# A decoder step on one core: constants and tokens ahead of eight modulation slabs, sixteen slabs between the projections' halves

## The chip, the core and the metric

The kernel runs on one NeuronCore of one Trainium2 chip. The number that counts is the device time of one execution in microseconds, the median of three runs.

## What is computed

One layer of a decoder, for 256 prompt tokens and 32 sample tokens (8 sequences of 4), so 288 rows of 1024. The part that matters here is its beginning:

```python
mod = silu(c) @ w_ada + b_ada            # 9 rows of c, w_ada is 1024 x 6144, six parts of 1024
sh1, sc1, ga1, sh2, sc2, ga2 = split(mod, 6)
h = rms_norm(x, g_norm1) * (1.0 + sc1) + sh1
p = h @ w_in                             # q_sb, k_sb, v_sb, q_mb, k_mb, v_mb (512 columns each), two gates
q_mb = rope(rms_norm(heads(q_mb), q_norm_g), pos)
k_mb = rope(rms_norm(heads(k_mb), k_norm_g), pos)
# then two attentions over prompt and paged caches, branch merge, output projection,
# second norm with sh2 and sc2, and a mixture of 32 experts, top 4
```

Only sh1 and sc1, the first third of `mod`, are needed for h. The second third (ga1, sh2) and the last third (sc2, ga2) are first used after the attention.

## The kernel before

Everything is written by hand, one block of instructions for each engine, with semaphores between them. Weights up to the output projection come through `ring`, four slots of 1 MB in SBUF. The list `stream` sets the order of the chunks. SyncE (SP) issues chunk n as soon as chunk n-4 is used; TensorE counts `used`. A chunk of `w_ada` is a slab (c, k): the third c (2048 columns) for 128 of the 1024 rows. There are 24 slabs. A chunk of `w_in` is a half: 512 columns for four of the eight row tiles. The six projections stand in the order PROJ: Q_MB, K_MB, V_SB, V_MB, Q_SB, K_SB (`at` = 0 to 5), two halves each. I call the halves of the first four W0 to W7. Each half is used in two quarters of 256 rows, counted 0 to 23 over all six: W0 is quarters 0 and 1, Q_SB takes 16 to 19, K_SB 20 to 23.

`AHEAD` slabs (12, all of the first third and half of the second) stand in front of W0 in the stream, and `BETWEEN` (2) behind each half, until all 24 are placed: they stand behind W0 to W5. The list `beside` tells TensorE which slabs to multiply behind which half.

How a half is used: ScalarE rounds each quarter of 256 rows to a high part (`mix_highs`, L801), GpSimd subtracts to get the low part (`mix_lows`, L646), and TensorE multiplies three products of high and low parts. Three places hold such quarters, so the rounding of quarter h waits until quarter h-3 is used. The first four projections have the tokens on the output's partitions (`natural`, banks 0 to 2 or 4 to 6 in turn), the last two have the columns there (`turned`, four banks: 4 to 7 for Q_SB, 0 to 3 for K_SB).

The start of TensorE (L1665 to L1720): it turns c once constants are there, turns biases and gains, multiplies slabs (0, 0) and (0, 1), turns the tokens (`turn_tokens`, L1679) when x is there, multiplies slabs (0, 2) to (0, 5), sums the squares of the rows (`sum_squares`, in front of slab (0, 6)), multiplies (0, 6) and (0, 7), turns the first third (`turn_modulation(0)`), and goes on with (1, 0) to (1, 3). ScalarE copies the accumulated third out of bank 3 (`copy_modulation`, L808) before TensorE may turn it or accumulate the next one there.

VectorE (L1153 to L1247): `norm(0)` takes the root, waits for the first third (`modulation(0)`, L1171), forms `gs` (`scaled_gain`, L1177), then for each half of the rows multiplies by the root (L1191), scales and shifts (L1196, four instructions; L1199, L1200 for the sample rows). ScalarE rounds that half of the rows (L814), VectorE takes its low part (L1204). After that come two passes, r = 0 for Q_MB and r = 1 for K_MB: squares and their sums (L1219, L1220), a wait for ScalarE's root (`head_rstd`, L819, in ScalarE's list behind the rounding of W5's and of W7's quarters), then norm and rotation (L1231 to L1244, three token tiles). Pass r ends with `nat_ready` and `modulation(1 + r)`, which adds the bias to the next third and raises `mod_ready`.

Waits of TensorE between projections: `proj_free` (ScalarE has copied an earlier projection out), at Q_SB `mod_ready` 2 and at K_SB `mod_ready` 3, because the turned thirds lie in bank 7 and bank 3:

```python
            if at == 4:
                pe.wait_ge(mod_ready, 2)
            if at == 5:
                pe.wait_ge(mod_ready, 3)
```

GpSimd's list around there: subtractions up to quarter 19, nine DMA issues that clear `choice_rows` (L627), a wait for pass r = 1 (`nat_ready` 2), the stores of the keys (L650, L651), subtractions of quarters 20 to 23, further stores, and then its share of the cache pages. The ACT queue of the DMA carries c, constants, biases, gains and the tokens, in this order (L775 to L782); the SP queue starts with slab 0; the POOL queue has the page table, gains of the heads and the router's weights (L618 to L622).

## Time and profile before

| | |
|---|---|
| median of 3 runs | 1611.82 us (1611.12 to 1613.33) |
| span of the profiled execution | 1606.7 us, 5.1 us less than the median of the runs |
| first projection starts | 52.65 us |
| Q_SB and K_SB start | 142.15 and 158.41 us |
| TensorE busy | 1374.6 us, 86% of the span |
| DMA mean | 343 GB/s |

The span runs from the first to the last instruction of one execution; a run's time holds that and what lies around it, so the span is the measure inside the trace and the median the measure between kernels. The page gives no other time for its execution. Its busy shares are means over very different stretches: the experts fill the last two thirds of the span, the stretch of the change is the first 173 us. In a timeline the last column in brackets is the idle time of the engine ahead of the row and what ended it. Matmuls of L1663 are of many kinds, told apart by their tiles: `ring,small` is a slab, `WL,WH` a natural projection, `WH,WL` a turned one, `hT,cst` the sum of squares.

### The profile page before, as it was taken

The page shows a single profiled execution, that of the slowest core. Times are in us where ns is not written, and L with a number is a line of the kernel's source. Part 1 is how long each engine was busy: PE and PEld are TensorE (multiplying, and loading weights), DVE is VectorE, ACT ScalarE, POOL GpSimd, SP SyncE. Part 2 cuts the span into 40 slices and gives each one's busy share as a digit, 9 for nine tenths or more (in the row PEclk, how much of TensorE's full clock was granted, in tenths as well). Part 3 has the DMA queues.
Part 4 walks back from the last instruction along what each step waited for, and adds up shares of the span by engine and source line. Part 5 has one row for each costly group of instructions (what it writes and reads, how often), then busy time and mean ns, then how long its engine had stood idle before and what let it go on. Part 6 is the DMA issues. An engine that isn't in the chain of part 4 may idle for free.

```text
span 1606.7 us, 21436 instructions
## 1 busy us (share of the span) xinstructions
PE 1374.6 (86%) x8287; PEld 731.9 (46%) x8287; DVE 423.8 (26%) x808; ACT 286.8 (18%) x505; POOL 292.6 (18%) x291
## 2 busy tenths in 40 slices
PE   4798977787899668999999989999999999976565
PEld 2356753353699634443444434344443434433222
DVE  2257245543113342121100212021121212111233
ACT  1213444334244110111000101001011100000001
POOL 1337523231177020101011010101101000101000
PEclk9799988898999768999999999999998999988677
DMA  9676887685654727999999999999999999999993
GB/s 332 260 269 228 318 286 280 249 311 210 238 182 138 284 92 260 426 422 427 425 423 425 424 423 413 426 399 423 425 410 422 391 426 406 425 425 422 423 413 149
DMA packets 93257, 551.62 MB, mean 343 GB/s; under 512 B 12571, under 2 KB 12679, under 8 KB 56706
## 3 DMA queue, kind: packets, MB, share of 16 engines
q1 hardware_dynamic: 73936, 492.20, 75.9%
q0 software_dynamic: 17648, 50.30, 8.5%
q10 hardware_dynamic: 1570, 7.73, 1.3%
q8 instruction: 66, 1.08, 0.3%
q14 instruction: 37, 0.30, 0.1%
HBM read 540.35 MB, written 17.83 MB: 347 GB/s over the span
## 4 chain that ended last, share of the span: by engine, by line
PE 57%; DMA 30%; DVE 6%; ACT 3%; issue 2%; POOL 1%; ACTq 0%; SPq 0%; POOLq 0%; DVEq 0%
PE PS L1663 51%; DMA wide<-in_w_down 14%; DMA wide<-in_w_gu 9%; PE PS L1841 4%; DMA ring<-in_w_in 3%; DMA arena<-choice_rows 1%; DMA arena<-in_x_sample 1%; POOL WL L646 1%; DMA ring<-in_cache_sb_v 1%; DMA ring<-in_w_ada 1%; PE PS L2040 1%; PE PS L2021 0%; PE PS L1817 0%; ACT WL L801 0%; DVE arena L1540 0%
## 5 line engine op out<-in xcount | busy, mean ns | idle before, releaser
L1663 PE MATMUL PS<-wide,arena 128*32 128x256 f32 (+2 forms) x4416 | 789.2, 516 | 88.1 <-DMA wide<-in_w_gu 49.5
L1663 PEld LDWEIGHTS PS<-wide,arena 128*32 128x32 f32 (+2 forms) x4416 | 321.8, 143 | 528.8 <-issue 385.2
L646 POOL TENSOR_TENSOR WL<-ring,WL 128x1024 fp32r<-128x1024 f32 x48 | 119.3, 2498 | 129.7 <-ACT WL L801 129.6
L716 POOL DMA_INDIRECT choice_rows<-arena,rows_of x28 | 28.7, 1026 | 592.5 <-ACT arena L1067 374.0
L1663 PE MATMUL PS<-WH,WL 128*128 128x288 f32 x768 | 105.8, 298 | 7.9 <-POOL WL L646 3.2
L1663 PEld LDWEIGHTS PS<-WH,WL 128*128 128x128 f32 x768 | 103.9, 190 | 11.7 <-issue 5.1
L801 ACT ACTIVATE WL<-ring 128x1024 fp32r<-128x1024 f32 x56 | 58.2, 1055 | 148.1 <-DMA ring<-in_w_in 91.9
L1663 PE MATMUL PS<-WL,WH 128*128 128x512 f32 (+1 forms) x288 | 72.9, 414 | 10.5 <-DVE WH L1204 5.5
L1546 DVE TENSOR_SCALAR arena<-PS 128x256 f32<-128x256 f32 (+1 forms) x23 | 12.2, 529 | 260.4 <-PE PS L1663 260.1
L1075 ACT ACTIVATE arena<-arena 128x256 f32<-128x256 f32 (+1 forms) x23 | 11.5, 500 | 381.1 <-DVEq L1547 381.1
L1663 PE MATMUL PS<-ring,arena 128*32 128x512 f32 x256 | 63.2, 670 | 16.9 <-DMA ring<-in_cache_sb_v 14.0
L1841 PE MATMUL PS<-cst,ring 128*128 128x128 f32 x512 | 65.0, 283 | 13.4 <-ACT arena L894 5.6
L1524 DVE TENSOR_TENSOR arena<-PS,arena 128x512 f32<-128x512 f32 x9 | 6.2, 692 | 263.0 <-PE PS L1663 263.0
L1841 PEld LDWEIGHTS PS<-cst,ring 128*128 128x128 f32 x512 | 58.2, 145 | 32.1 <-issue 26.6
L1663 PEld LDWEIGHTS PS<-WL,WH 128*128 128x128 f32 (+1 forms) x288 | 48.8, 172 | 37.5 <-DVE WH L1204 7.3
L1050 ACT ACTIVATE arena<-arena 128x512 f32<-128x512 f32 x18 | 11.3, 630 | 300.4 <-DVEq L1526 287.8
L697 POOL PARTITION_BROADCAST arena<-arena x9 | 20.6, 2294 | 162.8 <-issue 162.8
L1663 PE MATMUL PS<-arena 128*32 128x32 f32 (+5 forms) x392 | 40.7, 405 | 9.7 <-ACT arena L920 6.1
L1507 DVE COPY small<-PS 128x1 f32<-128x1 f32 x32 | 5.1, 158 | 163.3 <-PE PS L1663 159.1
L707 POOL DMA_INDIRECT arena<-token_rows,rows_of x32 | 33.7, 1054 | 76.4 <-issue 40.9
L2040 PE MATMUL PS<-cst,arena 128*128 128x128 f32 x136 | 28.6, 332 | 16.7 <-DVE arena L1540 9.5
L1663 PEld LDWEIGHTS PS<-ring,arena 128*32 128x32 f32 x256 | 15.1, 121 | 58.4 <-issue 58.4
(280 smaller groups left out, 1145.7 us busy)
## 6 DMA issues: line engine op xcount, KB each, us to landing
wide<-in_w_gu SPq DMA_DIRECT2D x128, 2048.0 KB, 21.5
wide<-in_w_down SPq DMA_DIRECT2D x128, 1024.0 KB, 25.4
ring<-in_w_ada SPq DMA_DIRECT2D x24, 1024.0 KB, 6.8
ring<-in_w_in SPq DMA_DIRECT2D x20, 1024.0 KB, 8.1
ring<-in_cache_sb_k SPq DMA_DIRECT2D x32, 256.0 KB, 4.5
ring<-in_cache_sb_k POOLq DMA_DIRECT2D x32, 256.0 KB, 5.3
ring<-in_cache_sb_v SPq DMA_DIRECT2D x32, 256.0 KB, 4.1
ring<-in_cache_sb_v POOLq DMA_DIRECT2D x32, 256.0 KB, 4.9
```

The costliest lines, as they stand in the source:

```text
L646: pool.tensor_tensor(low, raw_half(h), high.bitcast(F32), ALU.subtract).then_inc(mix_low, 1)
L697: pool.partition_broadcast(bb, bgrow[0:1, :], P).then_inc(bb_ready, 1)
L707: pool.indirect_dma_start(XR[it % 2 if isinstance(it, int) else 0][:, 0:D // n], None, H2.rearrange("t (h n) -> (t h) n", h=n), bass.Indir ...
L716: pool.indirect_dma_start((Y4 if isinstance(it, int) else Y4_late).rearrange("t (h n) -> (t h) n", h=n), bass.IndirectOffsetOnAxis(ap=rows ...
L801: act.activation(mix_part(h)[0], raw_half(h), ACT.Copy).then_inc(mix_high, 1)
L1050: act.activation(e1, (g1, u1)[h], ACT.Sigmoid, scale=ALPHA).then_inc(e_ready, 1)
L1075: act.activation(e1[:, 0:FF // n], g1[:, 0:FF // n], ACT.Sigmoid, scale=ALPHA).then_inc(e_ready, 2)
L1524: ordered(0, TT(g1, PS[:, 0, :], bb[:, 0:512], ALU.add))
L1546: chain(TS(g, PS[:, 0, 0:w], LIMIT, None, ALU.min))
L1663: return T.matmul(out, lhsT, rhs, start=start, stop=stop, skip_group_check=True)
L1841: last = T.transpose(PS[:, key_bank(tp), p * P:(p + 1) * P], slot4(chunk)[:, pg, p * P:(p + 1) * P], ident)
L2040: last = T.transpose(PS[:, 2 + h, k * P:(k + 1) * P], cols[:, at % 2::2], ident)
```

## The change

The constants and the tokens are issued on SP's queue ahead of the stream, no longer on ACT's. `AHEAD` falls from 12 to 8, so only the first third stands in front of W0, and the other sixteen slabs stand behind W0 to W7. TensorE turns the tokens before it touches a slab, and sums the squares in front of slab (0, 3). VectorE multiplies all rows by the root before it waits for the first third. The copies of the second and last third on ScalarE move to behind K_MB and V_MB, there between the two pairs of quarters; the second third is turned behind V_SB, the last one within Q_SB, ahead of its third quarter. VectorE adds both of them, `modulation(1)` and `modulation(2)`, behind both passes.

```diff
-        AHEAD, BETWEEN = DT + DT // 2, 2
+        AHEAD, BETWEEN = DT, 2
...
         def _(sp):
+            sp.dma_start(cst[:, :], t["constants"]).then_inc(in_const, 16)
+            sp.dma_start(xn[:, 0:2, :], t["x_prompt"][0].rearrange("(a p) n -> p a n", p=P)).then_inc(in_x, 16)
+            sp.dma_start(xn[0:NSM, 2, :], t["x_sample"].rearrange("b t n -> (b t) n")).then_inc(in_x, 16)
             for n, item in enumerate(stream):
...
-            act.dma_start(cst[:, :], t["constants"]).then_inc(in_const, 16)
...
-            act.dma_start(xn[:, 0:2, :], t["x_prompt"][0].rearrange("(a p) n -> p a n", p=P)).then_inc(in_x, 16)
-            act.dma_start(xn[0:NSM, 2, :], t["x_sample"].rearrange("b t n -> (b t) n")).then_inc(in_x, 16)
...
                 last.then_inc(proj_free, 1)
-                if at in (0, 2):
-                    copy_modulation(1 + at // 2)
                 if at == 1:
                     head_rstd(0)
                 mix_highs(4 * at + 6, min(4 * at + 8, 24))
+                if at in (1, 3):
+                    copy_modulation((at + 1) // 2)
                 if at == 2:
                     head_rstd(1)
                 mix_highs(4 * at + 8, min(4 * at + 10, 24))
...
                 V.reciprocal(rst, rst).then_inc(ms_ready, 1)
+                dve.wait_ge(rstd_ready, k + 1)
+                chain(TT(hT[:, :, :], xT[:, :, :], rst.unsqueeze(1).to_broadcast([P, DT, NTOK]), ALU.mult))
                 if k == 0:
                     modulation(0)
                     scaled_gain(0)
-                dve.wait_ge(rstd_ready, k + 1)
                 for half in ((slice(0, 4), slice(4, DT)) if k == 0 else (slice(0, DT),)):
                     n = half.stop - half.start
-                    chain(TT(hT[:, half, :], xT[:, half, :], rst.unsqueeze(1).to_broadcast([P, n, NTOK]), ALU.mult))
...
                 dve.sem_inc(nat_ready, 1)
-                modulation(1 + r)
+            modulation(1)
+            modulation(2)
             scaled_gain(1)
...
-                if (c, k) == (0, 6):
+                if (c, k) == (0, 3):
                     sum_squares(0)
...
-            pe.wait_ge(set_copy, 1)
-            for k in range(2):
-                modulation(0, k)
             pe.wait_ge(in_x, 32)
             for n in range(6):
                 turn_tokens(n)
-            for k in range(2, DT):
+            pe.wait_ge(set_copy, 1)
+            for k in range(DT):
                 modulation(0, k)
             turn_modulation(0)
...
-                    turned(0, hP, proj_bank(at), DT)
+                    turned(0, hP, proj_bank(at), DT, lambda q: turn_modulation(2) if (at, q) == (4, 2) else None)
                 else:
                     natural(proj_bank(at), (beside[at, 0], beside[at, 1]))
-                if at in (1, 3):
-                    turn_modulation((at + 1) // 2)
+                if at == 2:
+                    turn_modulation(1)
```

## Rows read from the trace of the kernel before

**Rows 1.** The page: its head, and the chain that ended last, by line.
```profile
span 1606.7 us, 21436 instructions
...
PE PS L1663 51%; DMA wide<-in_w_down 14%; DMA wide<-in_w_gu 9%; PE PS L1841 4%; DMA ring<-in_w_in 3%; DMA arena<-choice_rows 1%; DMA arena<-in_x_sample 1%; POOL WL L646 1%; DMA ring<-in_cache_sb_v 1%; DMA ring<-in_w_ada 1%; PE PS L2040 1%; PE PS L2021 0%; PE PS L1817 0%; ACT WL L801 0%; DVE arena L1540 0%
```

**Rows 2.** Timeline of TensorE, first tokens: start us, us, engine, line, operation.
```profile
23.14 1.09 PE L1679 MATMUL PS<-cst,arena 128*128 128x128 f32 x8 [2.07 <-DMA arena<-in_x_sample]
```

**Rows 3.** Timeline of all engines, sum of squares to the first projection.
```profile
29.19 4.15 PE L1663 MATMUL PS<-hT,cst 128*128 128x288 f32 x16
...
35.22 1.05 PE L1663 MATMUL PS<-ring,small 128*9 128x512 f32 x8 [0.91 <-DMA ring<-in_w_ada]
...
38.14 0.23 DVE L1177 SCALAR_TENSOR_TENSOR gs<-modT,small 128x72 f32<-128x72 f32 x1 [0.15 <-DVE modT L1171]
...
47.88 2.00 ACT L801 ACTIVATE WL<-ring 128x1024 fp32r<-128x1024 f32 x2 [10.95 <-DMA ring<-in_w_in]
...
49.79 1.15 ACT L814 ACTIVATE WH<-hT 128x1152 fp32r<-128x1152 f32 x1
51.04 1.55 DVE L1204 TENSOR_TENSOR WH<-hT,WH 128x1152 fp32r<-128x1152 f32 x1 [8.06 <-ACT WH L814]
```

**Rows 4.** Timeline of TensorE, W0.
```profile
52.65 11.43 PE L1663 MATMUL PS<-WL,WH 128*128 128x512 f32 x36 [5.55 <-DVE WH L1204]
```

**Rows 5.** Timeline of TensorE and GpSimd, Q_SB to K_SB.
```profile
142.15 13.04 PE L1663 MATMUL PS<-WH,WL 128*128 128x288 f32 x96
...
149.67 4.94 POOL L627 DMA_DIRECT2D choice_rows<-arena  x9
...
158.41 14.30 PE L1663 MATMUL PS<-WH,WL 128*128 128x288 f32 x96 [3.21 <-POOL WL L646]
```

**Rows 6.** Windows of 10 us: busy time by engine, PEclk, DMA share, GB/s.
```profile
0.00:10.00 10.00, 0.00 (x0) 0.00 (x0) 1.70 (x2) 2.34 (x2) 4.46 (x10) 1.00 0.84 229
10.00:20.00 10.00, 4.04 (x25) 1.73 (x26) 0.52 (x3) 0.00 (x0) 0.00 (x0) 1.00 0.98 373
20.00:30.00 10.00, 7.93 (x67) 3.75 (x60) 2.88 (x6) 3.23 (x2) 0.00 (x0) 1.00 0.89 300
30.00:40.00 10.00, 7.06 (x42) 3.09 (x40) 4.51 (x6) 1.21 (x3) 0.00 (x0) 1.00 1.01 425
```

**Rows 7.** L1196 alone in the timeline, its durations min/median/max ns, GpSimd's first two subtractions.
```profile
39.80 1.38 DVE L1196 TENSOR_SCALAR hT<-hT,gs,modT 128x256 f32<-128x256 f32 x4
...
L1196 DVE TENSOR_SCALAR hT<-hT,gs,modT x4: 402/404/2449, 52.5 to 55.5; 128x256 f32<-128x256 f32 x4
...
49.02 5.79 POOL L646 TENSOR_TENSOR WL<-ring,WL 128x1024 fp32r<-128x1024 f32 x2 [43.35 <-ACT WL L801]
```

**Rows 8.** Timeline of ScalarE, TensorE and SP's queue, W5 to W7.
```profile
109.00 2.01 ACT L801 ACTIVATE WL<-ring 128x1024 fp32r<-128x1024 f32 x2 [7.01 <-DMA ring<-in_w_in]
...
110.64 1.90 PE L1663 MATMUL PS<-ring,small 128*9 128x512 f32 x16
...
112.60 29.75 SPq L541 DMA_DIRECT2D ring<-in_w_in  x6
...
121.37 2.00 ACT L801 ACTIVATE WL<-ring 128x1024 fp32r<-128x1024 f32 x2 [10.36 <-DMA ring<-in_w_in]
...
125.01 16.95 PE L1663 MATMUL PS<-WL,WH 128*128 128x512 f32 x72 [1.72 <-POOL WL L646]
```

**Rows 9.** Timeline of VectorE and ScalarE, the two passes.
```profile
102.02 2.88 DVE L1231 TENSOR_TENSOR arena<-arena,small 128x512 f32<-128x512 f32 x1 [16.56 <-ACT small L819]
...
119.69 0.31 DVE L1171 TENSOR_TENSOR modT<-PS,small 128x144 f32<-128x144 f32 x1
...
130.43 0.21 ACT L819 ACTIVATE small<-small 128x24 f32<-128x24 f32 x1
...
152.65 0.31 DVE L1171 TENSOR_TENSOR modT<-PS,small 128x144 f32<-128x144 f32 x1
```

**Rows 10.** Window of K_SB's first microseconds, columns as in rows 6.
```profile
158.00:160.00 2.00, 1.59 (x7) 1.63 (x8) 0.00 (x0) 0.00 (x0) 2.00 (x2) 0.50 1.03 346
```

## The prediction

> **What bounds the kernel now.** I read the page's chain first [rows 1]: matmuls (L1663) and the expert weights fill most of it, and the change touches neither the experts nor their loads. It sits in the first 173 us. From the last projection on, every step waits for the one before it, and the first expert weights are asked for only when the ring's last chunks are used. So a shift of the last projection's start (K_SB) reaches the end in full, and I count up to there. Then the timeline of the first stretch: the tokens land at 23 us [rows 2], the eighth slab (slab 7) is multiplied at 35.22 and the first half of projection weights, W0, is picked up at 47.88 [rows 3]. The first projection starts at S = 52.65 [rows 4]: it waits for W0, then for two roundings on ScalarE and for the high and low parts of the rows. From there the halves W0 to W7 of the four natural projections follow each other; Q_SB starts at 142.15, right behind them, and K_SB at 158.41 [rows 5]. The windows show the DMA at 425 GB/s only from 30 us on [rows 6].
>
> **Part 1, the loads.** No byte is added or removed: three issues move from the ACT queue to the head of SP's, so slab 0 now stands behind 1.8 MB there. Up to slab 7 that is 8.4 MB of slabs and 2.0 MB of others, 10.4 MB. Before, 11.2 MB had moved when slab 7 was used at 35.22 (2.29 + 3.73 + 3.00 and 2.2 of the fourth window [rows 6]), so a chunk is complete when some 0.8 MB of later ones have come with it. The window at 300 GB/s is the one in which TensorE held slabs 2 and 3 back until the tokens were there [rows 2, 6]. With the tokens first it goes: 6.0 MB by 20 us, the other 5.2 MB at 425 GB/s, which puts slab 7 at 32.2 us and W0 (1 MB more) at 34.7 instead of 47.88. Bounds: 31 us if the second window, too, runs at 425; 35 if the sum of squares, which now stands in front of slab 3 on TensorE, keeps slab 3's slot and with it slab 7's issue. I take 32.2: slabs 0 to 2 are there by 20 us, the sum takes some 4.15 us [rows 3], and slab 3's slot is free near 26, six microseconds ahead.
> The rows give 229 GB/s for the first ten microseconds [rows 6]. The Trainium skill (DMA: Bandwidth & Descriptors, Anatomy of one DMA) fits a transfer as about 2.0 us plus its bytes at 436 GB/s; by it slab 7 would land near 27 us, an estimate from that page, and the sum below would come out 5 us lower. The trace disagrees: 2.29 MB took ten microseconds, where the page's fit gives about 7.
>
> **Part 2, the start of the first projection.** From slab 7's multiplication to the end of the scaled gain it takes 38.37 - 35.22 = 3.15 us [rows 3], and still will. The multiplication of the rows by the root (L1191) moves ahead of that and is hidden: VectorE waits for slab 7 there. Then come four scale-and-shift instructions (L1196), 1.38 us when alone [rows 7], and two more of 0.3. But W0 is now only 2.5 us behind slab 7, so GpSimd's first two subtractions start 2.5 + 1.1 = 3.6 us after slab 7 (1.1 from 47.88 to 49.02 [rows 3, 7]), just as these four run. The rows show what happens then: one L1196 took 2.45 us instead of 0.40 while GpSimd subtracted, and between two subtractions one VectorE instruction gets through (5.79 us for the two [rows 7], with L1204 at 51.04 between them [rows 3]). So two of the four pass, the third waits for subtraction one (6.3 us after slab 7), the fourth for subtraction two (9.0), and the rows' first half is ready at 9.9. High part 1.15, low part 1.4 to 1.55 [rows 3]: S = 32.2 + 12.6 = 44.8. Without the collision the rows are ready at 5.2, ScalarE is done with W0 at 4.5, and S = 32.2 + 7.8 = 40. I take 44.8, as the two spans overlap by nearly their whole length. Gain here: 7.9 us.
>
> **Part 3, the halves.** Before, W0 to W5 carried two slabs each and W6 and W7 none; W6 started at 125.01 = S + 72.4, and W6 and W7 took 16.95 us together [rows 8]. Now all eight carry two. A pair costs TensorE 1.90 us [rows 8]. One wait is new: the copy of the second modulation third moves behind the rounding of W5 on ScalarE, 109.00 + 2.01 + 0.6, while the first slab of the last third, which needs that bank, could start at 110.64 [rows 8]: 1.0 us. W5 is queued behind it, so all later halves move. W7 and its pair end at S + 72.4 + 1.0 + 2 x (8.5 + 1.9) + 0.6 = S + 94.8, where W7 ended at S + 89.2 before.
>
> **Part 4, the wait that Q_SB gets.** Q_SB waits for mod_ready 2, and VectorE's modulation(1) now stands behind both passes over the normalised queries and keys. Before, it came between them, at 119.69 [rows 9], and nobody waited for it. The second pass needs the root of the keys' sums (L819), which ScalarE takes after rounding W7. Before, W7 had no slabs ahead of it and the root came at 130.43 [rows 9]. Now W7 is issued when W5's pair is done (S + 71.6), behind two slabs; W6, in that place, was issued at 112.60 and picked up at 121.37 [rows 8], 8.8 us later. I take 8.5, because part of a slab is through by then: W7 at S + 80.1, two roundings and the root, S + 82.4. The pass took 17.5 us for the queries (102.02 to 119.6) with three instructions held by GpSimd, and 22.0 for the keys with five [rows 9]. At 2.1 us a hold [rows 7] the bare pass is 11.2 to 11.5 us. In the new place GpSimd subtracts for W7, then for W8 and W9 as these land: four to five holds, 19.6 to 21.7 us. With modulation(1), 0.45, Q_SB starts at A = S + 102.5 to S + 104.6; I take S + 103.5, which leaves TensorE idle for 8.7 us. Bounds: no hold at all gives S + 94.8, set by TensorE; the upper end is S + 104.6. So A = 148.3, against 142.15.
>
> **Part 5, up to K_SB.** From Q_SB's start to K_SB's it took 16.26 us [rows 5]: a quarter of Q_SB, rounding and subtraction of quarter 19, nine row-clearing issues (4.94 us [rows 5]), two stores, quarter 20's subtraction. All keep their order. But Q_SB starts at the lower clock after the idle time. K_SB, after 3.2 us without work, was granted 0.50 (1.2 of 2.4 GHz) at first [rows 10] and took 14.30 us instead of 13.04 [rows 5]; W0, after 5.5 us, took 11.43 [rows 4] instead of 8.5 [rows 8]. So 1.3 to 2.9; I take 1.3, from the same kind of matmuls, as only Q_SB's first quarter lies in the path: 17.6. The third modulation is turned and added within Q_SB; K_SB does not wait for it.
>
> **Sum.** K_SB starts at 148.3 + 17.6 = 165.9, against 158.41: 7.5 us later. The profiled execution's span is 1606.7 us [rows 1], and some 5.1 us lie between it and the median of 1611.82; I keep them: 1619.3. The three runs spread over 0.14%, so 0.2% (3.2 us) is about what can be told from no change.
>
> **Rivals.** The forecast has a chance of 0.55. *Faster, because VectorE is not late*: it decides at whether the key pass ends before W7's pair does. If W0 lands some 4 us behind slab 7 instead of 2.5, the four instructions are through and S = 40; if the key pass meets hardly a hold, it ends by S + 94.8, Q_SB starts at 134.8 without idle time, K_SB at 151.1: 7.3 us earlier, 1604.5. For it speaks that the bare pass takes 11 us; against it, the three and five holds of the two passes seen, at the same spacing of halves. Chance 0.16. *The early start and the wait cancel, no change*: S = 40 and A = S + 101.5 put K_SB at 159.1, 0.7 later, 1612.5. Chance 0.12. *The loads run at full rate from the first microsecond*: K_SB's start is 5 us before the forecast's, 1614.1; against it speaks the first window [rows 6]. Chance 0.07. The Trainium skill's fit (DMA: Bandwidth & Descriptors, Anatomy of one DMA) is that case. *The ring stalls as well*: slab 7 at 35, S = 47.6, five holds, 2.9 us at the lower clock: 47.6 + 104.6 + 19.2 = 171.4, 13 us later, 1624.8. Chance 0.10.
>
> **How the numbers follow.** 1619.3 is the likeliest case. Slower by over 0.2%: 0.55 + 0.10. Within: 0.12 + 0.07. Faster: 0.16. The range from 1608 to 1625 holds the cases that cancel and the ring's stall and leaves out most of the faster case.
>
> **What would show it.** Right: ScalarE picks W0 up near 35 us; scale-and-shift instructions of over 2 us near 36 to 41; the first projection near 45; TensorE idle for 8 to 9 us ahead of Q_SB, with modulation(1) the last to come; the keys' root some 82 us behind S. Wrong: Q_SB right behind W7's pair (part 4 falls), S near 40 (part 2), slab 7 later than 34 us (part 1), or time that comes or goes behind K_SB's start, where I cost everything at nothing because all of it follows that start.

## The result, and the profile after

The changed kernel is **slower by some 5.5 us**: the ratio of its runs to those of the kernel before is 1.0034, with a 95% interval from 1.0022 to 1.0046, that is 3.5 to 7.4 us. Its median is 1614.64 us (18 runs) against 1610.38 us (18 runs); the two medians lie 4.3 us apart. I had forecast 1619.3, 7.5 us more than before. The direction and the mechanism held; the size came out some 2 us smaller. One execution of the first experiment's kernel below took 2379.42 us at a granted clock of 0.68, and medians and ratios leave it out.

The page of the changed kernel, its head and the chain that ended last:

```profile
span 1612.4 us, 21434 instructions
...
PE PS L1664 50%; DMA wide<-in_w_down 15%; DMA wide<-in_w_gu 7%; PE PS L1840 4%; DMA arena<-choice_rows 3%; DMA ring<-in_w_in 2%; DMA ring<-in_w_ada 1%; DMA ring<-in_cache_sb_v 1%; POOL WL L649 1%; PE PS L2039 1%; DMA choice_rows<-arena,rows_of 0%; PE PS L2020 0%; PE PS L1816 0%; DMA ring<-in_cache_mb_v 0%; DVE arena L1232 0%
```

The span grew by 5.7 us, from 1606.7 [rows 1]. The chain has the same large members. New is its last entry: L1232, an instruction of the key pass on VectorE, is now on the path. From K_SB's start to the end it took 1606.7 - 158.41 = 1448.3 us before [rows 1, 5] and 1612.4 - 164.09 = 1448.3 after, so in these two executions the whole difference arises ahead of K_SB. That the two agree to 0.1 us is chance: in the other executions below it took 1443 to 1450 us. (Lines have moved by one to three: L1664 is L1663 of before, L649 is L646, L630 is L627.)

First the start. Timeline of all engines after, from the tokens to the first projection (start us, us, engine, line, operation; in brackets the idle time ahead and what ended it):

```profile
10.84 4.32 PE L1680 MATMUL PS<-cst,arena 128*128 128x128 f32 x24
...
32.34 1.90 PE L1664 MATMUL PS<-ring,small 128*9 128x512 f32 x8 [1.92 <-DMA ring<-in_w_ada]
35.03 2.00 ACT L801 ACTIVATE WL<-ring 128x1024 fp32r<-128x1024 f32 x2
36.17 4.64 POOL L649 TENSOR_TENSOR WL<-ring,WL 128x1024 fp32r<-128x1024 f32 x2 [30.50 <-ACT WL L801]
...
36.63 1.97 DVE L1177 SCALAR_TENSOR_TENSOR gs<-modT,small 128x72 f32<-128x72 f32 x1
38.64 3.29 DVE L1196 TENSOR_SCALAR hT<-hT,gs,modT 128x256 f32<-128x256 f32 x4
...
45.11 10.23 PE L1664 MATMUL PS<-WL,WH 128*128 128x512 f32 x36 [9.04 <-DVE WH L1204]
```

The tokens are turned from 10.84 us on instead of 23.14 [rows 2]. Slab 7 is multiplied at 32.34 instead of 35.22 and W0 is picked up at 35.03 instead of 47.88 [rows 3]. But between W0 and the first projection there are now 10 us: VectorE's last instructions for the rows stand beside GpSimd's two subtractions. L1177 took 1.97 us where it took 0.23 before [rows 3], and the four L1196 took 3.29 us, where they take 1.38 alone [rows 7]. S is 45.11 instead of 52.65 [rows 4].

Windows of the changed kernel (busy time by engine, PEclk, DMA share, GB/s):

```profile
0.00:10.00 10.00, 0.99 (x8) 0.93 (x8) 1.93 (x3) 2.34 (x2) 4.46 (x10) 1.00 0.82 218
...
20.00:30.00 10.00, 8.08 (x56) 3.53 (x48) 4.84 (x3) 0.44 (x1) 0.00 (x0) 1.00 1.01 417
...
146.00:148.00 2.00, 1.72 (x7) 1.75 (x8) 0.13 (x1) 0.00 (x0) 0.00 (x0) 0.50 0.00 0
```

The hole of 300 GB/s in the third window of before [rows 6] is filled (417). The first window is as slow as it was (218, before 229).

Now the wait of Q_SB. Timeline of all engines after, from W7's landing to K_SB:

```profile
122.81 2.01 ACT L801 ACTIVATE WL<-ring 128x1024 fp32r<-128x1024 f32 x2 [7.19 <-DMA ring<-in_w_in]
...
124.72 0.20 ACT L819 ACTIVATE small<-small 128x24 f32<-128x24 f32 x1
124.96 1.93 DVE L1231 TENSOR_TENSOR arena<-arena,small 128x512 f32<-128x512 f32 x1 [6.51 <-ACT small L819]
126.48 8.56 PE L1664 MATMUL PS<-WL,WH 128*128 128x512 f32 x36 [0.16 <-POOL WL L649]
126.92 2.77 DVE L1232 TENSOR_TENSOR arena<-arena,small 128x512 f32<-128x512 f32 x1
134.97 1.90 PE L1664 MATMUL PS<-ring,small 128*9 128x512 f32 x16
135.63 5.12 POOL L649 TENSOR_TENSOR WL<-ring,WL 128x1024 fp32r<-128x1024 f32 x2 [6.49 <-ACT WL L801]
135.71 2.84 DVE L1231 TENSOR_TENSOR arena<-arena,small 32x512 f32<-32x512 f32 x1
138.58 2.71 DVE L1232 TENSOR_TENSOR arena<-arena,small 32x512 f32<-32x512 f32 x1
141.36 2.58 POOL L649 TENSOR_TENSOR WL<-ring,WL 128x1024 fp32r<-128x1024 f32 x1 [0.61 <-ACT WL L801]
141.67 2.55 DVE L1240 TENSOR_TENSOR arena<-arena,cst 32x256 f32<-32x256 f32 x1
145.82 0.31 DVE L1171 TENSOR_TENSOR modT<-PS,small 128x144 f32<-128x144 f32 x1
146.28 8.76 PE L1664 MATMUL PS<-WH,WL 128*128 128x288 f32 x48 [9.41 <-DVEq L1174]
164.09 14.53 PE L1664 MATMUL PS<-WH,WL 128*128 128x288 f32 x96 [2.21 <-POOL WL L649]
```

W7's pair of slabs ends at 134.97 + 1.90 = 136.87, and TensorE then stands idle for 9.41 us. What ends that time is the semaphore behind modulation(1) (L1174). It comes at 146 because the key pass ran from 124.96 to 145.7, with five instructions of 1.93 to 2.84 us that take 0.4 or 0.7 us where GpSimd is quiet. Q_SB's first half of 48 matmuls then takes 8.76 us at a granted clock of 0.50 in its first two microseconds. In the experiments below, where Q_SB follows without such an idle time, the same half takes 6.66.

So the gain and the loss, against before:

| stretch | before | after | difference |
|---|---|---|---|
| start to S | 52.65 | 45.11 | -7.54 |
| S to Q_SB | 89.50 | 101.17 | +11.67 |
| Q_SB to K_SB | 16.26 | 17.81 | +1.55 |
| K_SB to the end | 1448.3 | 1448.3 | 0.0 |

### The profile page after: what moved, and what is told of

Read it like the earlier page. It is cut to its first block, busy times and chain, and to the rows that moved or that the text cites. A ratio compares the mean times of both kernels' runs of the same rounds, so it can differ in the third digit from the quotient of the medians.

```text
span 1612.4 us, 21434 instructions
## 1 busy us (share of the span) xinstructions
PE 1373.6 (85%) x8287; PEld 735.0 (46%) x8287; DVE 424.5 (26%) x807; ACT 286.5 (18%) x505; POOL 290.0 (18%) x291
## 4 chain that ended last, share of the span: by engine, by line
PE 56%; DMA 30%; DVE 8%; ACT 3%; issue 2%; POOL 1%; SPq 0%; POOLq 0%; DVEq 0%; ACTq 0%
PE PS L1664 50%; DMA wide<-in_w_down 15%; DMA wide<-in_w_gu 7%; PE PS L1840 4%; DMA arena<-choice_rows 3%; DMA ring<-in_w_in 2%; DMA ring<-in_w_ada 1%; DMA ring<-in_cache_sb_v 1%; POOL WL L649 1%; PE PS L2039 1%; DMA choice_rows<-arena,rows_of 0%; PE PS L2020 0%; PE PS L1816 0%; DMA ring<-in_cache_mb_v 0%; DVE arena L1232 0%
## 5 line engine op out<-in xcount | busy, mean ns | idle before, releaser
L1664 PE MATMUL PS<-wide,arena 128*32 128x256 f32 (+2 forms) x4416 | 787.5, 516 | 90.2 <-DMA wide<-in_w_gu 49.6
L1664 PEld LDWEIGHTS PS<-wide,arena 128*32 128x32 f32 (+2 forms) x4416 | 322.2, 143 | 528.6 <-issue 389.1
L649 POOL TENSOR_TENSOR WL<-ring,WL 128x1024 fp32r<-128x1024 f32 x48 | 117.6, 2461 | 141.7 <-ACT WL L801 141.6
L1664 PE MATMUL PS<-WH,WL 128*128 128x288 f32 x768 | 111.4, 308 | 17.6 <-DVEq L1174 9.4
L1664 PEld LDWEIGHTS PS<-WH,WL 128*128 128x128 f32 x768 | 109.3, 199 | 22.5 <-issue 14.4
L1664 PE MATMUL PS<-WL,WH 128*128 128x512 f32 (+1 forms) x288 | 71.9, 409 | 13.8 <-DVE WH L1204 9.0
L1664 PE MATMUL PS<-ring,arena 128*32 128x512 f32 x256 | 63.8, 676 | 15.4 <-DMA ring<-in_cache_sb_v 13.9
L1664 PEld LDWEIGHTS PS<-WL,WH 128*128 128x128 f32 (+1 forms) x288 | 48.2, 170 | 39.6 <-DVE WH L1204 9.4
L1050 ACT ACTIVATE arena<-arena 128x512 f32<-128x512 f32 x18 | 11.3, 630 | 300.3 <-DVEq L1527 287.7
L1664 PE MATMUL PS<-arena 128*32 128x32 f32 (+5 forms) x392 | 42.3, 415 | 9.7 <-ACT arena L920 6.1
L2039 PE MATMUL PS<-cst,arena 128*128 128x128 f32 x136 | 28.0, 327 | 18.3 <-DVE arena L1541 9.5
L1664 PEld LDWEIGHTS PS<-ring,arena 128*32 128x32 f32 x256 | 15.3, 123 | 57.8 <-issue 57.8
```

The lines of the kernel that those rows point to most:

```text
L649: pool.tensor_tensor(low, raw_half(h), high.bitcast(F32), ALU.subtract).then_inc(mix_low, 1)
L1050: act.activation(e1, (g1, u1)[h], ACT.Sigmoid, scale=ALPHA).then_inc(e_ready, 1)
L1664: return T.matmul(out, lhsT, rhs, start=start, stop=stop, skip_group_check=True)
L2039: last = T.transpose(PS[:, 2 + h, k * P:(k + 1) * P], cols[:, at % 2::2], ident)
```

## The experiments

My theory: the early loads pay, a collision on VectorE takes back a part of it, and the place of modulation(1) behind the key pass costs more than the loads gain. The rivals: the loss lies in the sixteen slabs that stand between the halves (their pairs, or the late copy of a third on ScalarE), or the loads bring nothing. The first four experiments each undo one part of the change; the next ones combine what was found and take apart what is left. Behind K_SB's start the profiled executions of this study took 1443 to 1450 us, so a single span says little about a few microseconds; the starts inside the trace and the ratio of many runs are both given. The experiments ran on three chips (one to four, five to eight, and nine), each beside the kernel before, so only their ratios compare, not their medians.

**One: modulation back between the passes.**

```diff
                 dve.sem_inc(nat_ready, 1)
-            modulation(1)
-            modulation(2)
+                modulation(1 + r)
             scaled_gain(1)
```

> The changed kernel with modulation(1) back between VectorE's two passes; all else as changed. Theory (Q_SB waits for modulation(1), which stands behind the key pass): Q_SB starts right behind W7's pair, near 137.2 us instead of 146.28, although the key pass still ends near 145.7. K_SB then waits for GpSimd's list: near 155 instead of 164.09. Time about 9 us under the changed kernel and 3 us (0.2%) under the kernel before: ratio to before near 0.998. Rival (the pairs beside W6 and W7 and the lower clock make the loss, VectorE's order does not matter): Q_SB starts earlier but K_SB stays within 2 us of 164, ratio near 1.003.

Measured: 1607.07 us (11 runs), ratio to before 0.9978 (0.9961 to 0.9994). The loss is gone. Timeline of all engines of this kernel, W7 to K_SB:

```profile
128.27 10.15 PE L1663 MATMUL PS<-WL,WH 128*128 128x512 f32 x36 [2.64 <-POOL WL L649]
...
140.19 6.66 PE L1663 MATMUL PS<-WH,WL 128*128 128x288 f32 x48
...
143.56 2.01 ACT L801 ACTIVATE WL<-ring 128x1024 fp32r<-128x1024 f32 x2 [3.61 <-DMA ring<-in_w_in]
149.78 4.94 POOL L630 DMA_DIRECT2D choice_rows<-arena  x9
158.50 14.54 PE L1663 MATMUL PS<-WH,WL 128*128 128x288 f32 x96 [4.50 <-POOL WL L649]
```

Q_SB follows W7's pair without idle time, at 140.19, and K_SB starts at 158.50, 5.6 us earlier than with the change. The mechanism is as expected; the place is 3 us later than I had worked out (137.2 and 155), because W7 landed late, TensorE waited 2.64 us for it, and W7 then took 10.15 us instead of 8.56. The last rows show what binds next: Q_SB's second half of weights lands at 143.56, two subtractions follow, then nine clearing issues on GpSimd, 4.94 us in all, then K_SB's first subtraction. K_SB comes 14.9 us behind that landing, and TensorE waits 4.50 us for it.

**Two: the root of the keys earlier.** modulation(1) stays behind both passes; only ScalarE takes the root (L819) ahead of W7's first quarter, not behind it.

```diff
                 if at == 1:
                     head_rstd(0)
+                if at == 2:
+                    head_rstd(1)
                 mix_highs(4 * at + 6, min(4 * at + 8, 24))
                 if at in (1, 3):
                     copy_modulation((at + 1) // 2)
-                if at == 2:
-                    head_rstd(1)
```

> The changed kernel with ScalarE's root for the keys ahead of the rounding of W7's quarters; modulation(1) stays behind both passes. Theory (the wait is made of the root's place behind W7's landing plus the key pass): the root comes near 118.5 us instead of 124.72, when VectorE's sums are done; the key pass runs free until GpSimd subtracts for W7, is held twice and ends near 134.5 instead of 145.7; Q_SB starts near 137.2, set by TensorE, K_SB near 155, ratio to before near 0.998, the same as with modulation(1) between. Rival (GpSimd's subtractions hold the pass in any place, so it stays some 21 us long): the pass ends near 140, Q_SB starts there, K_SB near 158, ratio near 1.000.

Measured: 1607.86 us, ratio 0.9987 (0.9970 to 1.0005). Timeline of all engines of this kernel:

```profile
117.17 0.22 ACT L819 ACTIVATE small<-small 128x24 f32<-128x24 f32 x1 [2.33 <-DVEq L1226]
132.85 0.31 DVE L1171 TENSOR_TENSOR modT<-PS,small 128x144 f32<-128x144 f32 x1
140.48 6.65 PE L1664 MATMUL PS<-WH,WL 128*128 128x288 f32 x48
158.41 15.52 PE L1664 MATMUL PS<-WH,WL 128*128 128x288 f32 x96 [4.32 <-POOL WL L649]
```

The root comes at 117.17 instead of 124.72, the key pass takes 15.3 us with two held instructions instead of 20.7 with five, and modulation(1) begins 7.6 us ahead of Q_SB's start. Q_SB and K_SB again stand some 3.3 us behind the expectation (137.2 and 155), for the same reason: TensorE waited 2.68 us for W7, which then took 10.12 us. Together with the first experiment this settles the part that decides: both leave the sixteen slabs where the change put them, both take away only Q_SB's wait, by different ways, and both bring K_SB back by 5.6 to 5.7 us and the ratio below that of the change, whose interval theirs do not touch. The slabs between the halves are not what costs.

**Three: only one quarter rounded ahead of the rows.** GpSimd has one subtraction to do before the rows are ready, not two.

```diff
             copy_modulation(0)
-            mix_highs(0, 2)
             for n in range(2):
+                mix_highs(n, n + 1)
                 act.wait_ge(h_ready, n + 1)
```

> The changed kernel with ScalarE rounding only W0's first quarter ahead of the first half of the rows, and the second quarter behind it. So GpSimd has one subtraction, not two, while VectorE scales and shifts. Theory (the two subtractions hold VectorE at the start): the scaled gain and the four instructions wait for one subtraction only, the rows are ready near 40.6 us instead of 42.4, the first projection starts near 43.2 instead of 45.11, and Q_SB and K_SB move by the same 1.9 us, to 144.4 and 162.2; ratio to before near 1.002. Rival (the start is set by W0's landing and ScalarE, not by the holds): the first projection stays at 45 or comes later, because W0's second quarter is rounded later.

Timeline of all engines of this kernel, first projection and Q_SB:

```profile
36.36 1.96 DVE L1177 SCALAR_TENSOR_TENSOR gs<-modT,small 128x72 f32<-128x72 f32 x1
38.36 1.38 DVE L1196 TENSOR_SCALAR hT<-hT,gs,modT 128x256 f32<-128x256 f32 x4
42.91 11.20 PE L1664 MATMUL PS<-WL,WH 128*128 128x512 f32 x36 [7.10 <-DVE WH L1204]
...
144.49 8.04 PE L1664 MATMUL PS<-WH,WL 128*128 128x288 f32 x48 [9.28 <-DVEq L1174]
```

S is 42.91, 2.2 us earlier (expected 43.2); Q_SB and K_SB come at 144.49 and 161.59 (144.4 and 162.2). The four L1196 are back at 1.38 us; L1177 is still held by the one subtraction that is left. Measured: 1611.22 us, ratio 1.0011 (0.9994 to 1.0028), so some 3.7 us less than with the change (the two intervals overlap a little; the starts in the trace carry the reading). Q_SB's idle time of 9.28 us shows that the wait travels with S: it is set by the chain that starts there, not by a fixed time.

**Four: the loads back on the old queue.** Constants and tokens are issued on ACT's queue in the old order, everything else stays as changed.

```diff
         def _(sp):
-            sp.dma_start(cst[:, :], t["constants"]).then_inc(in_const, 16)
-            sp.dma_start(xn[:, 0:2, :], t["x_prompt"][0].rearrange("(a p) n -> p a n", p=P)).then_inc(in_x, 16)
-            sp.dma_start(xn[0:NSM, 2, :], t["x_sample"].rearrange("b t n -> (b t) n")).then_inc(in_x, 16)
...
             act.dma_start(cn[1:1 + NSEQ, :], t["c_sample"]).then_inc(in_c, 16)
+            act.dma_start(cst[:, :], t["constants"]).then_inc(in_const, 16)
...
+            act.dma_start(xn[:, 0:2, :], t["x_prompt"][0].rearrange("(a p) n -> p a n", p=P)).then_inc(in_x, 16)
+            act.dma_start(xn[0:NSM, 2, :], t["x_sample"].rearrange("b t n -> (b t) n")).then_inc(in_x, 16)
```

> The changed kernel with the constants and tokens back on the ACT queue, in the old order; all else as changed. Theory (the head of SP's queue is what lets TensorE start, part 1): constants come near 14 us and tokens near 23, no slab is used before that, the sum of squares runs near 29, slab 7 is used near 39 instead of 32.34, the first projection starts near 51, K_SB near 170; ratio to before near 1.007. Rival (Q_SB's wait hides it, or slabs land first and catch up): the first projection starts within 2 us of 45.1, ratio near 1.003.

Measured: 1627.43 us (4 runs), ratio 1.0108 (1.0080 to 1.0137). Timeline of all engines of this kernel, and one of its windows:

```profile
22.66 4.66 PE L1680 MATMUL PS<-cst,arena 128*128 128x128 f32 x24 [5.75 <-DMA arena<-in_x_sample]
27.25 4.90 PE L1664 MATMUL PS<-ring,small 128*9 128x512 f32 x24
...
56.37 11.32 PE L1664 MATMUL PS<-WL,WH 128*128 128x512 f32 x36 [9.58 <-DVE WH L1204]
```

```profile
20.00:30.00 10.00, 7.34 (x40) 4.79 (x44) 3.26 (x6) 2.30 (x2) 0.00 (x0) 1.00 0.08 24
```

The place of the loads matters more than I thought, now that TensorE's order has changed with them: S is 56.37, 11.3 us later than with the change and 5 later than expected. The order on TensorE is why. It now turns the tokens before it touches a slab, so with the tokens at 22.66 no slab is used before 27.25, the four places of the ring stay full, and the DMA moves 24 GB/s for a whole window. Moving TensorE's tokens ahead of the slabs is right only with the tokens at the head of the queue; the two edits belong together. So the 11.3 us are the price of one edit without the other, not what the loads bring by themselves; that is the eighth experiment. The third rival, that the loads bring nothing, falls here for the changed kernel and there for the one before.

**Five: one, two and three together.**

> The changed kernel with all three of the earlier edits: modulation(1) between the passes, the keys' root ahead of W7's rounding, one quarter of W0 rounded ahead of the rows. Theory (the start and the wait are separate prices, and behind Q_SB GpSimd's list sets K_SB, some 20 us behind the end of W7: W9's landing 5.1, two subtractions, the row clearing, two stores and quarter 20): first projection near 43, W7 used near 133.5, Q_SB near 135.4 without a wait for the modulation, K_SB near 153.5; ratio to before near 0.997. Rival (the wait's end moves into something else as large): K_SB no earlier than the 158.4 to 158.5 of the runs that cure the wait alone, ratio 0.998 or above.

Measured: 1605.70 us, ratio 0.9979 (0.9964 to 0.9994): faster than before. Timeline of all engines of this kernel:

```profile
146.06 4.94 POOL L630 DMA_DIRECT2D choice_rows<-arena  x9
154.77 15.01 PE L1663 MATMUL PS<-WH,WL 128*128 128x288 f32 x96 [4.30 <-POOL WL L649]
```

S was 42.29, Q_SB 136.87, K_SB 154.77, within 1.5 us of the expectation. Against the first experiment alone the ratio is the same within the intervals; the trace has K_SB 3.7 us earlier.

**Six: twelve slabs ahead again**, on the fifth kernel, with the copies of the thirds at their old places on ScalarE. It tells what the smaller `AHEAD` alone is worth.

```diff
-        AHEAD, BETWEEN = DT, 2
+        AHEAD, BETWEEN = DT + DT // 2, 2
...
                 last.then_inc(proj_free, 1)
+                if at in (0, 2):
+                    copy_modulation(1 + at // 2)
...
-                if at in (1, 3):
-                    copy_modulation((at + 1) // 2)
```

> The kernel of e5_three_undone with twelve slabs ahead of W0 again, as before the change (the copies of the second and last third on ScalarE in their old places, which that order needs). Theory (what moving four slabs is worth by itself): W0 is picked up near 45 instead of 35, first projection near 49.9, W6 and W7 carry no pairs, Q_SB near 139.5, K_SB near 155.0 to 155.8, so 2 us more than with eight ahead; ratio near 0.998. Rival (eight ahead is what pays, ten microseconds of it): K_SB near 160 or later, ratio near 1.001.

Measured: 1606.69 us, ratio 0.9998 (0.9984 to 1.0012). Timeline of TensorE of this kernel:

```profile
49.63 10.12 PE L1663 MATMUL PS<-WL,WH 128*128 128x512 f32 x36 [5.85 <-DVE WH L1204]
...
156.90 13.03 PE L1663 MATMUL PS<-WH,WL 128*128 128x288 f32 x96 [3.21 <-POOL WL L649]
```

S is 7.3 us later than in the fifth kernel, but Q_SB (140.30) only 3.4 and K_SB only 2.1: the four slabs that no longer stand in front have to be loaded and multiplied behind W6 and W7 (3.8 us at 1.90 a pair), and most of the time comes back there. So the sixteen slabs between the halves are worth about 2 us, not the 7 that the first projection's start suggests. The ratios of the two kernels do not separate it from nothing with certainty.

**Seven: the clearing ahead of quarter 18.** The first and fifth kernels both end at the same place: GpSimd clears rows while TensorE waits for its subtraction. On the fifth kernel the nine issues move two quarters up.

```diff
-            mix_lows(0, 20)
+            mix_lows(0, 18)
             pool.wait_ge(qp_zero, 1)
             zero_rows(Y4, QP.rearrange("p b a c -> p (b a c)"), zeroed)
+            mix_lows(18, 20)
```

> The kernel of e5_three_undone with GpSimd's nine row-clearing issues behind quarter 17's subtraction instead of behind quarter 19's, where it waits for W9. Theory (GpSimd's list sets K_SB): the clearing falls into idle time of GpSimd, K_SB starts when Q_SB ends, near 151 to 152, 2 us earlier than without it; ratio near 0.996. Rival (the clearing's 4.7 MB of writes hold up W9 by as much as is gained): K_SB within 1 us of e5_three_undone's or later.

Measured: 1600.44 us, ratio **0.9954** (0.9938 to 0.9971), the best of this study and faster than both kernels, by about 7 us against before. Timeline of all engines of this kernel:

```profile
100.37 1.90 PE L1664 MATMUL PS<-ring,small 128*9 128x512 f32 x16 [2.26 <-ACT arena L809]
...
137.75 4.94 POOL L630 DMA_DIRECT2D choice_rows<-arena  x9
137.96 6.65 PE L1664 MATMUL PS<-WH,WL 128*128 128x288 f32 x48
...
145.15 13.06 PE L1664 MATMUL PS<-WH,WL 128*128 128x288 f32 x96
```

The same 4.94 us now lie beside Q_SB's first half, at a time when GpSimd would wait for the next weights. Q_SB's second half and K_SB's first have become one row of 96 matmuls: the gap of 4.30 us ahead of K_SB is gone, and K_SB starts near 151.7 (the middle of that row). Against the fifth kernel that is 3.1 us by K_SB's start and 4.0 us by the ratios, whose intervals overlap a little.

**Eight: the loads alone, on the kernel before.** Twelve slabs ahead, all of VectorE's and ScalarE's order as before; only the three issues at the head of SP's queue, the tokens turned first and the sum of squares ahead of slab 3.

```diff
         def _(sp):
+            sp.dma_start(cst[:, :], t["constants"]).then_inc(in_const, 16)
+            sp.dma_start(xn[:, 0:2, :], t["x_prompt"][0].rearrange("(a p) n -> p a n", p=P)).then_inc(in_x, 16)
+            sp.dma_start(xn[0:NSM, 2, :], t["x_sample"].rearrange("b t n -> (b t) n")).then_inc(in_x, 16)
...
-            act.dma_start(cst[:, :], t["constants"]).then_inc(in_const, 16)
...
-            act.dma_start(xn[:, 0:2, :], t["x_prompt"][0].rearrange("(a p) n -> p a n", p=P)).then_inc(in_x, 16)
-            act.dma_start(xn[0:NSM, 2, :], t["x_sample"].rearrange("b t n -> (b t) n")).then_inc(in_x, 16)
...
-                if (c, k) == (0, 6):
+                if (c, k) == (0, 3):
                     sum_squares(0)
...
-            pe.wait_ge(set_copy, 1)
-            for k in range(2):
-                modulation(0, k)
             pe.wait_ge(in_x, 32)
             for n in range(6):
                 turn_tokens(n)
-            for k in range(2, DT):
+            pe.wait_ge(set_copy, 1)
+            for k in range(DT):
                 modulation(0, k)
```

> The kernel before with one part of the change alone: constants and tokens at the head of SP's queue, tokens turned ahead of all slabs, the sum of squares in front of slab 3; twelve slabs ahead and all else as before. Theory (the loads are worth what W0's landing moves): W0 is picked up near 45 instead of 47.88, the first projection starts near 49.9, everything behind keeps its distance, K_SB near 155.7, ratio 0.998. Rival (the loads bring nothing without the slabs' move): first projection within 1 us of 52.65, ratio 1.000.

Measured: 1606.53 us, ratio 0.9985 (0.9971 to 0.9999). Timeline of ScalarE and TensorE of this kernel:

```profile
45.25 2.00 ACT L801 ACTIVATE WL<-ring 128x1024 fp32r<-128x1024 f32 x2 [10.38 <-DMA ring<-in_w_in]
...
155.71 15.51 PE L1663 MATMUL PS<-WH,WL 128*128 128x288 f32 x96 [3.71 <-POOL WL L649]
```

W0 is picked up 2.6 us earlier than before [rows 3], S is 50.01 and K_SB 155.71, both where they were expected, and all of the 2.7 us stay. This is the part of the change that pays by itself.

**Nine: the copy of the second third earlier**, on the seventh kernel. Its row at 100.37 shows TensorE waiting 2.26 us for ScalarE's copy (L809), the wait that I had priced at 1.0 us. Here the copy stands ahead of W5's rounding.

```diff
                 if at == 1:
                     head_rstd(0)
+                if at == 1:
+                    copy_modulation(1)
...
-                if at in (1, 3):
-                    copy_modulation((at + 1) // 2)
+                if at == 3:
+                    copy_modulation(2)
```

> The kernel of e7_clear_early with ScalarE's copy of the second third ahead of the rounding of W5's quarters instead of behind it. Theory (part 3's new wait: the first slab of the last third waits for that copy): the idle time of 2.26 us ahead of W4's pair goes, and W5, W7, Q_SB and K_SB come 1 to 2 us earlier: K_SB near 150 to 151 instead of 151.8; ratio near 0.995. Rival (W5's rounding behind the copy, or W7's landing, sets the pace there): the idle time goes, but W5 waits as long for its quarter, K_SB within 0.5 us of 151.8 or later, ratio unchanged.

Measured: 1603.38 us (7 runs), ratio 0.9954 (0.9935 to 0.9973), the same as without it. Timeline of TensorE, ScalarE and GpSimd of this kernel:

```profile
99.61 1.91 PE L1666 MATMUL PS<-ring,small 128*9 128x512 f32 x16
...
132.65 1.90 PE L1666 MATMUL PS<-ring,small 128*9 128x512 f32 x16
132.96 2.00 ACT L802 ACTIVATE WL<-ring 128x1024 fp32r<-128x1024 f32 x2 [10.74 <-DMA ring<-in_w_in]
...
136.59 8.14 PE L1666 MATMUL PS<-WH,WL 128*128 128x288 f32 x48 [2.03 <-POOL WL L649]
138.93 4.94 POOL L630 DMA_DIRECT2D choice_rows<-arena  x9
146.32 18.92 PE L1666 MATMUL PS<-WH,WL 128*128 128x288 f32 x140 [1.16 <-POOL WL L649]
```

The wait is gone (99.61 has no brackets), and W7's pair ends at 132.65 + 1.90 = 134.55, 3.5 us earlier than in the seventh kernel. But Q_SB's first weights are picked up only at 132.96, 9.1 us behind their issue at 123.90; in the seventh kernel they were there at 131.57, 8.1 us behind it. So Q_SB waits 2.03 us for GpSimd's subtraction of them, starts 1.4 us earlier instead of 3.5, and takes 8.14 us instead of 6.65 (granted clock 0.53 in the window from 138 to 140 us). The clearing stands behind that subtraction, is now 1.2 us later and holds quarter 18 up, and Q_SB's second half comes 1.2 us later than in the seventh kernel. What was won up to W7 was given back at the landing of Q_SB's weights and, behind it, in GpSimd's list.

All ten kernels side by side, K_SB's start in the trace against what the runs measured (difference to before, from the ratio at 1610 us):

| kernel | S | Q_SB | K_SB | K_SB - 158.41 | measured |
|---|---|---|---|---|---|
| changed | 45.11 | 146.28 | 164.09 | +5.7 | +5.5 |
| one | 43.96 | 140.19 | 158.50 | +0.1 | -3.5 |
| two | 44.29 | 140.48 | 158.41 | 0.0 | -2.1 |
| three | 42.91 | 144.49 | 161.59 | +3.2 | +1.8 |
| four | 56.37 | 158.23 | 175.29 | +16.9 | +17.4 |
| five | 42.29 | 136.87 | 154.77 | -3.6 | -3.4 |
| six | 49.63 | 140.30 | 156.90 | -1.5 | -0.3 |
| seven | 42.98 | 137.96 | 151.7 | -6.7 | -7.4 |
| eight | 50.01 | 138.95 | 155.71 | -2.7 | -2.4 |
| nine | 42.94 | 136.59 | 152.9 | -5.5 | -7.4 |

K_SB's start in the kernels seven and nine is worked out from a merged row, 48 matmuls (6.6 us) behind its start. Except for the first experiment, K_SB's shift and the measured difference agree within the interval of about 2.7 us. There the runs say 3.6 us less than the trace's single execution, a little more than the interval allows. That execution took 1610.04 us, the second longest of its eleven and 3.0 us above their median; which of its waits the others did not have is not shown.

## Why the prediction was right, and where its size was off

*The path up to K_SB.* Right: K_SB's start moved by 5.7 us where the runs moved by 5.5, and over the ten kernels the two go together. What follows it differed by up to 7 us between the executions, so the equal 1448.3 us of these two are luck.

*Part 1, the loads.* Right in its terms: slab 7 was used at 32.34 (32.2 forecast), W0 at 35.03 (34.7). The rival in which the loads run at full rate from the first microsecond falls: the first window has 218 GB/s. The rule of the Trainium skill that I had weighed there (DMA: Bandwidth & Descriptors, Anatomy of one DMA), which the page fits to single transfers issued from GpSimd, would have had slab 7 at 27 us by my estimate from that page; the trace has 32.34. The ring did not stall either: the third window moved 417 GB/s.

*Part 2, the start of the first projection.* S came at 45.11 (44.8 forecast), and the third experiment shows that the collision is the cause, since one subtraction less brings 2.2 us. The way to it was not quite as forecast: slab 7 ran at the lower clock (1.90 us instead of 1.05 [rows 3], granted clock 0.50 in the window from 32 to 34 us), so the scaled gain came later and was itself the first to be held, with one of the four instructions behind it, instead of two of the four. That this made so little of S has a reason: in both cases the second hold ends with GpSimd's second subtraction (36.17 + 4.64 = 40.81), and little follows it.
The Trainium skill (SBUF — State Buffer, Who interferes with whom) has it that VectorE and GpSimd share a pair of ports as an exclusive lock, which VectorE needs for an instruction with two inputs in SBUF or in its two-port modes: whichever starts first has it for its whole instruction, and the other stands. The trace agrees in the rows at hand: L1177, begun 0.46 us behind the first subtraction, ends at 38.60, when that one is about through (36.17 + 4.64 / 2 = 38.49), the longest L1196 took 2.32 us instead of 0.40, and the two subtractions took their usual 4.64.

*Parts 3 and 4, from S to Q_SB.* Here lies nearly all of the error. I had Q_SB at S + 103.5 and it came at S + 101.2. **The step that failed is the time of the keys' root**, forecast at S + 82.4 and measured at 124.72 = S + 79.6, 2.8 us earlier. W0 took 10.23 us, not 11.43 [rows 4], as the lower clock ended sooner (granted 1.00 in the window from 49 us, 4 us behind its start; before, 0.50 up to 58 us, 5 us behind it): 1.2. I had charged 1.0 us for the wait for the modulation copy, but the copy at 101.31 ended before TensorE was through with W4, which itself had been slowed to 10.13 us after an idle time; the charge did not fall due in this execution. (In the kernels one to five and seven W4's pair did wait, 1.2 to 2.5 us, for the same copy, so where the charge falls due it is more than the 1.0 us that I had priced.) W7 landed 8.3 us behind its issue (8.5 forecast), and roundings and root took 1.9 (2.3). The sum is 1.2 + 1.0 + 0.2 + 0.4 = 2.8. So Q_SB's 101.2 lies below the 102.5 to 104.6 that part 4 took for it. The rest held: from the root to Q_SB 21.6 us (21.1 forecast) with five instructions held (four to five forecast), TensorE idle for 9.41 (8.7). The first two experiments show that this wait is what turns the change from a gain into a loss; the collision at the start costs some 2 us of its own (third experiment).

*Part 5.* 17.8 us from Q_SB to K_SB (17.6 forecast), with the lower clock in Q_SB's first quarter as forecast.

*The sum.* -7.5 + 11.7 + 1.5 = +5.7 against -7.9 + 14.0 + 1.3 = +7.5. The time itself, 1614.64, lies 4.7 us below 1619.3, and 1.4 of these are the kernel before, whose median fell from 1611.82 of three runs to 1610.38 of eighteen. It happens to lie next to the 1614.1 of the rival with the loads at full rate, which the trace rules out at slab 7: the number alone could not have told the two apart. The 5.1 us that I put between a span and a median are mostly not a time outside the span: a run's time is 1.7 us above its span (1614.12 and 1612.4 for the changed kernel's profiled execution); the rest is that one execution of before was quicker than its median. The rivals in which VectorE is not late, or the two effects cancel, fall with the same rows: S near 40 needed the four instructions through before GpSimd began, and GpSimd began at 36.17, ahead of all of them.

*What I had not looked at:* that the start's gain would not have reached K_SB in full even without the wait. My rival without it had Q_SB at S + 94.8 and K_SB 16.3 us behind Q_SB. In the first experiment Q_SB came at S + 96.2, with W7 landing late, and K_SB 18.3 us behind it, as the path turns to Q_SB's second half of weights and the clearing behind it. So S was 8.7 us earlier than before (43.96 against 52.65), and K_SB in that execution was not (158.50 against 158.41).

## What to carry to other kernels

An instruction that one engine waits for should not stand in another engine's list behind a long pass which itself waits for something late: ask of each wait what is queued ahead of it, not what it needs. A start that comes earlier is worth only what the next bound leaves of it; here 7 us at the first projection were 2 at the last, and 3 more came only when nine issues of 0.55 us each on GpSimd went from the path into a gap. And where one engine holds another up, as GpSimd's subtractions did VectorE here, a load that comes closer to the work that it feeds can bring the two together: the weights came 12.9 us earlier, and the rows' preparation then took 3.7 us longer than the same instructions take alone.

## What the runs showed that I had not expected

An instruction of 0.23 us (L1177) took 1.97 us beside a subtraction on GpSimd: here the hold cost what was left of the other's instruction, whatever the length of its own. The same order of chunks did not land alike: W7 was picked up 8.3 us behind its issue (114.48 to 122.81) in the changed kernel and 9.7 us (114.94 to 124.6) in the first experiment, where TensorE then idled 2.64 us and W7 took 10.15 us instead of 8.56. So a wait of 2.6 us cost 4.2. These landings fall into two groups: 9.6 to 9.7 us in the kernels one, two, five and seven, where TensorE then waited 2.6 to 2.8 us for W7, and 8.1 to 8.3 us in the changed kernel, three, four and nine, where it waited under 1 us. What separates the groups is not shown, nor, from one execution each, how much a kernel's K_SB owes to it. Last, the nine clearing issues beside the weights of Q_SB's second half, in the seventh kernel, did not hold up these weights, which were picked up 5.2 us behind the start of W7's pair with or without them (136.12 to 141.27 in the seventh kernel, 135.03 to 140.24 in the fifth), nor TensorE: that half followed the first with an interruption of 0.1 us beside the turning of the last third.
